# The norm of queries and keys as jobs of the fused stage, with 32-row sums and one joint root, and the next up tile ahead of a gated MLP's down tiles

**Profile.** One profiled execution on the slowest core, in us unless ns is written; L12 is line 12 of the kernel. 1 busy time (PEld: TensorE's weight loads), 2 busy tenths in 40 slices (PEclk: granted clock), 3 DMA queues, 4 the chain that ended last, 5 costly groups with the idle time before them and its releaser, 6 DMA issues. The chain is left out here.

```text
span 4761.0 us, 47348 instructions
## 1 busy us (share of the span) xinstructions
PE 4461.9 (94%) x18304; PEld 2144.6 (45%) x18304; DVE 2742.8 (58%) x3995; ACT 900.9 (19%) x1438; POOL 399.9 (8%) x252
## 2 busy tenths in 40 slices
PE   8999998999999989999998989998899898999998
PEld 3444443344444434444563434443677443444443
DVE  7655774745555552243552665465576557776677
ACT  1003431200000100132323030122344311111011
POOL 1006421000000100000221010000000100000001
PEclk9999999999999999999998989999899899999999
DMA  3222213111111212212213212334331210111111
GB/s 112 71 82 88 75 54 128 63 43 44 44 45 44 85 71 92 81 45 74 85 43 137 100 44 106 118 116 149 97 82 42 84 60 31 49 44 45 44 42 55
DMA packets 165990, 347.26 MB, mean 73 GB/s; under 512 B 76855, under 2 KB 79303, under 8 KB 165512
## 3 DMA queue, kind: packets, MB, share of 16 engines
q1 hardware_dynamic: 153224, 308.97, 19.1%
q0 software_dynamic: 6784, 24.78, 1.5%
q10 hardware_dynamic: 5760, 10.49, 0.6%
HBM read 253.93 MB, written 90.24 MB: 72 GB/s over the span
## 5 line engine op out<-in xcount | busy, mean ns | idle before, releaser
L172 PE MATMUL mlp_bank<-mlp_u,mlp_s 128*128 128x512 f32 x808 | 354.5, 594 | 0.4 <-DVEq L297 0.4
L172 PE MATMUL p_bank<-p_t,p_s 128*128 128x512 f32 x672 | 296.3, 597 | 5.6 <-DVEq L1022 5.6
L172 PE MATMUL mlp_bank<-mlp_x,mlp_s 128*128 128x512 f32 x576 | 258.9, 592 | 0.0
L172 PEld LDWEIGHTS mlp_bank<-mlp_u,mlp_s 128*128 128x128 f32 x808 | 154.5, 191 | 196.3 <-issue 192.6
L277 ACT ACTIVATE mlp_p<-mlp_bank 128x512 f32<-128x512 f32 x70 | 41.4, 592 | 936.5 <-PE mlp_bank L172 897.9
L287 DVE TENSOR_TENSOR mlp_sum_u<-mlp_bank,mlp_p 128x512 f32<-128x512 f32 x70 | 48.4, 692 | 289.0 <-PE mlp_bank L172 274.3
L172 PEld LDWEIGHTS p_bank<-p_t,p_s 128*128 128x128 f32 x672 | 128.5, 192 | 168.9 <-issue 167.3
L172 PEld LDWEIGHTS mlp_bank<-mlp_x,mlp_s 128*128 128x128 f32 x576 | 109.4, 190 | 137.8 <-issue 134.2
L172 PE MATMUL mlp_bank<-stream_x,mlp_s 128*128 128x512 f32 x336 | 151.0, 592 | 0.0
L388 POOL TENSOR_TENSOR mlp_x<-mlp_x 128x1024 f32<-128x1024 f32 x2 | 5.2, 2613 | 1670.7 <-ACT mlp_x L375 1670.7
L277 ACT ACTIVATE p_p<-p_bank 128x512 f32<-128x512 f32 x30 | 17.9, 598 | 674.1 <-PE p_bank L172 640.9
(11 more groups left out here) (773 smaller groups left out, 8591.0 us busy)
## 6 DMA issues: line engine op xcount, KB each, us to landing
mlp_w<-in_w_up SPq DMA_DIRECT2D x38, 512.0 KB
proj<-p_ev SPq DMA_DIRECT2D x38, 512.0 KB, 3.6
tail_mlp_w<-in_w_up SPq DMA_DIRECT2D x22, 512.0 KB, 4.1
p_w<-in_w_out SPq DMA_DIRECT2D x16, 512.0 KB, 4.1
mid_mlp_w<-in_w_up SPq DMA_DIRECT2D x16, 512.0 KB, 4.3
mid_mlp_w<-in_w_down SPq DMA_DIRECT2D x16, 512.0 KB, 4.3
mlp_w<-in_w_down SPq DMA_DIRECT2D x16, 512.0 KB
p_w<-in_w_in SPq DMA_DIRECT2D x16, 512.0 KB, 5.5
```

The source lines that it names most:

```text
L172: mm = nc.tensor.matmul(self.bank[product - 1][:, :], lhs[:, p, :], rhs(name, p), start=p == 0, stop=p == kp - 1)
```

**Starting point.**

| what | value |
|---|---|
| time, median of 3 runs | 4757.77 us (4756.24 to 4762.59) |
| the profiled execution: time, span | 4762.8 us, 4761.0 us |
| PE (TensorE matmul) busy | 4461.9 us (94%) |
| DVE (VectorE) busy | 2742.8 us (58%) |
| ACT (ScalarE) busy | 900.9 us (19%) |
| POOL (GpSimd) busy | 399.9 us (8%) |
| granted TensorE clock, mean | 0.967 |

**Task.**

```python
def rmsnorm(x, w, eps=1e-6):
    return x * lax.rsqrt(jnp.mean(x * x, axis=-1, keepdims=True) + eps) * w

def fox_group(p, f_bias, q_norm_w, k_norm_w, o_norm_w):
    q, k, v, og, fl = jnp.split(p, [512, 1024, 1536, 2048], axis=-1)
    q = heads(rmsnorm(q.reshape(B, T, 8, 64), q_norm_w))
    k = heads(rmsnorm(k.reshape(B, T, 8, 64), k_norm_w))
    c = jnp.cumsum(log_sigmoid(fl + f_bias), axis=1)
    # per query block: softmax(q k^T / 8 + c_i - c_j, causal) v
    ...
    return rmsnorm(o.reshape(B, T, 8, 64), o_norm_w).reshape(B, T, 512) * sigmoid(og)

def rwkv7_group(p, ...):
    ...
    y = wkv7_scan(r, decay, k, v, -kk, kk * a)      # a recurrence over T, chunks of 64 in the kernel
    y = (y - mean(y)) * rsqrt(var(y) + 64e-5) * lnx_w + lnx_b
    return (y + bonus) * g

def conv_glu_ffn(h, w_up, conv_w, conv_b, w_down):  # 2816 hidden
    u = causal_depthwise_conv3(h @ w_up) + conv_b
    gate, val = jnp.split(u, 2, axis=-1)
    return (silu(gate) * val) @ w_down

def third_block(x, ...):
    p = rmsnorm(x, norm_mix_w) @ w_in
    x = x + concat([rwkv7_group(p[..., :1792], ...), fox_group(p[..., 1792:], ...)]) @ w_out
    x = x + conv_glu_ffn(rmsnorm(x, norm_ffn_w), ...)
    return rmsnorm(x, norm_final_w)
```

**Patch.** The stage `fqk` is gone. Its norm becomes jobs at the head of the fused stage's list: squares of queries on ScalarE and of keys on VectorE, the sums per head into four blocks of 32 rows (queries and keys, left and right half of time) of one 128x512 bank, one root over that whole bank, and sixteen spreads (`back`), each a 128-row by 512 matmul, interleaved with the recurrence. Queries and keys stay in SBUF; the forget gates' running sum is made at the head as well, and GpSimd issues its loads. GpSimd adds the causal mask to one 128x128 block at a time instead of whole rows. The other two calls of `compact_norm` use the same layout and one root for both groups, with the second group's squares on VectorE. In the gated MLP the first up tile of the next group stands ahead of the four down tiles, and its final product waits until they are read. In `rwin` one copy out of PSUM stands ahead of a square root.

```diff
+    if gated:
+        for n, job in enumerate(jobs):
+            if n and job[0] == "up" and job[2] == 0:
+                jobs.insert(n - KD // 2, jobs.pop(n))
...
+                def multiply(t):
+                    dve.wait_ge(sig_done, ups)
+                    ch.step(nc.vector.tensor_tensor(raw[0][:, :], raw[0][:, :], cv[0][:, :], ALU.mult))
+                    ch.step(nc.vector.tensor_tensor(U[:, t, :], raw[0][:, :], cv[1][:, :], ALU.mult))
...
+                        elif gated and o == KD // 2 - 1:
+                            multiply(0)
...
+                        if n == 0 or t:
+                            multiply(t)
...
@@ compact_norm @@
+    parts = [(gi, h) for gi in range(NG) for h in range(2)]
+    part_rows = [slice(64 * gi + 32 * h, 64 * gi + 32 * h + 32) for gi, h in parts]
+    same_eps = NG > 1 and groups[0]["eps"] == groups[1]["eps"]
...
+        sq = [[r.sb(f"sq{gi}{s}", [P, T]) for s in range(4 // NG)] for gi in range(NG)]
+        var, root, fix = (r.sb(n, [P, HT]) for n in ("var", "root", "fix"))
...
+        pick, back = r.sb("pick", [P, PER * 32]), r.sb("back", [P, len(parts), PER * P])
+        total = r.ps("total", [P, HT])
...
+                for j in range(PER):
+                    for gi in range(NG):
+                        pe.wait_ge(sq_ready[gi], j + 1)
+                    for h, cs in enumerate((LEFT, RIGHT)):
+                        for gi in range(NG):
+                            mm = nc.tensor.matmul(total[part_rows[2 * gi + h], :], pick[:, 32 * j:32 * j + 32],
+                                                  sq[gi][j % len(sq[gi])][:, cs], start=j == 0, stop=j == PER - 1)
+                    mm.then_inc(sq_used, 1)
...
+                pe.wait_ge(rstd_ready, 1)
+                for gi, j in keys:
+                    no = ring_no["back", gi, j]
+                    if no >= 2:
+                        pe.wait_ge(ring_free, no - 1)
+                    for h, cs in enumerate((LEFT, RIGHT)):
+                        mm = nc.tensor.matmul(ring[no % 2][:, cs], back[:, 2 * gi + h, j * P:(j + 1) * P], root[:, :],
+                                              start=True, stop=True)
+                    mm.then_inc(ring_done, 1)
...
+                for j in range(PER if NG > 1 else 0):
+                    x = x_of(1, j)
+                    await_x(dve, (1, j))
+                    if (1, j) in mean_order:
+                        no = ring_no["mean", 1, j]
+                        dve.wait_ge(ring_done, no + 1)
+                        nc.vector.scalar_tensor_tensor(x, ring[no % 2][:, :], -1.0 / width, x, ALU.mult, ALU.add).then_inc(centred, 1)
+                        dve.wait_ge(centred, j + 1)
+                        dve.sem_inc(ring_free, 1)
+                    if j >= len(sq[1]):
+                        dve.wait_ge(sq_used, j - len(sq[1]) + 1)
+                    nc.vector.tensor_tensor(sq[1][j % len(sq[1])][:, :], x, x, ALU.mult).then_inc(sq_ready[1], 1)
+                dve.wait_ge(sq_used, PER)
+                for gi in range(1 if same_eps else NG):
+                    some = slice(0, P) if same_eps else slice(64 * gi, 64 * gi + 64)
+                    ins = nc.vector.tensor_scalar(var[some, :], total[some, :], 1.0 / width, groups[gi]["eps"], ALU.mult, ALU.add)
+                ins.then_inc(var_ready, 1)
...
@@ rwkv_inputs, ScalarE @@
                     take_half(8 * j + 2)
+                    take_half(8 * j + 3)
                     act.wait_ge(inv_ready, j + 1)
                     nc.scalar.activation(Dd[:, :], Dd[:, :], ACT.Sqrt).then_inc(norm_ready, 1)
-                    take_half(8 * j + 3)
...
@@ norm_jobs, mix_jobs, rwkv_and_fox @@
+def norm_jobs():
+
+    first = [("biased",)]
+    first += [("square", j) for j in range(4)]
+    first += [("log_sigmoid",), ("var",), ("root",), ("sums",)]
+    return first, [("back", n, h) for n in range(len(QK_ORDER)) for h in range(2)]
...
+        if kind == "square":
+            return 16
+        if kind == "back":
+            return 8
+        if kind in ("biased", "log_sigmoid", "var", "sums", "root"):
+            return 0
...
+    lead, backs = norm_jobs()
+    a, b = rwkv_jobs(), lead + backs + fox_jobs()
+    FIRST, LAG = len(lead), 40
...
+        RING = [TP[:, :, :].rearrange("p t c -> p (t c)"), O[:, :]]
...
+                    if kind == "square":
+                        j = job[1]
+                        pe.wait_ge(picks_in, 16)
+                        pe.wait_ge(q_squared, j + 1)
+                        pe.wait_ge(k_squared, j + 1)
+                        for h in range(2):
+                            for g in range(2):
+                                rs = slice(64 * g + 32 * h, 64 * g + 32 * h + 32)
+                                mm = nc.tensor.matmul(S[0][rs, :], pick[:, 32 * j:32 * j + 32],
+                                                      Pr[2 * (j % 2) + g][:, h * HT:(h + 1) * HT], start=j == 0, stop=j == 3)
+                        mm.then_inc(sq_used, 1)
+                        return
+                    if kind == "back":
+                        n, h = job[1:]
+                        g, j = QK_ORDER[n]
+                        pe.wait_ge(backs_in, 64)
+                        pe.wait_ge(root_ready, 1)
+                        if n:
+                            pe.wait_ge(normed, 2 * n + h - 1)
+                        nc.tensor.matmul(RING[h], back[:, 2 * g + h, j * P:(j + 1) * P], root, start=True, stop=True)\
+                          .then_inc(ring_done, 1)
...
+                    if kind == "square":
+                        j = job[1]
+                        if j >= 2:
+                            act.wait_ge(sq_used, j - 1)
+                        nc.scalar.activation(Pr[2 * (j % 2)][:, :], QK[:, j, :], ACT.Square).then_inc(q_squared, 1)
+                    elif kind == "log_sigmoid":
+                        act.wait_ge(biased_f, 1)
+                        ach.step(nc.scalar.activation(fab, fx, ACT.Abs))
+                        ach.step(nc.scalar.activation(fab, fab, ACT.Exp, scale=-1.0))
+                        nc.scalar.activation(fab, fab, ACT.Ln, bias=1.0).then_inc(logged, 1)
+                    elif kind == "root":
+                        act.wait_ge(var_ready, 1)
+                        inverse_root(nc, ach, root, var, root_made)
...
+                    if kind == "biased":
+                        dve.wait_ge(f_in, 32)
+                        nc.vector.tensor_scalar(fx, fx, fb[:, 0:1], None, ALU.add).then_inc(biased_f, 1)
+                    elif kind == "square":
+                        j = job[1]
+                        if j >= 2:
+                            dve.wait_ge(sq_used, j - 1)
+                        nc.vector.tensor_tensor(Pr[2 * (j % 2) + 1][:, :], QK[:, 4 + j, :], QK[:, 4 + j, :], ALU.mult)\
+                          .then_inc(k_squared, 1)
+                    elif kind == "var":
+                        dve.wait_ge(sq_used, 4)
+                        nc.vector.tensor_scalar(var, S[0][:, :], 1.0 / HD, EPS, ALU.mult, ALU.add).then_inc(var_ready, 1)
+                    elif kind == "sums":
+                        dve.wait_ge(logged, 1)
+                        ch.step(nc.vector.tensor_scalar(fx, fx, 0.0, None, ALU.min))
+                        ch.step(nc.vector.tensor_tensor(fx, fx, fab, ALU.subtract))
+                        ch.step(nc.vector.tensor_tensor_scan(fc, ones[0:FH, 0:1].broadcast_to([FH, T]), fx, 0.0, ALU.mult, ALU.add))
+                        nc.vector.tensor_scalar(fab, fc, -1.0, None, ALU.mult).then_inc(fall_ready, 1)
+                    elif kind == "root":
+                        dve.wait_ge(var_ready, 1)
+                        dve.wait_ge(root_made, 1)
+                        newton(nc, ch, root, var, fix)
+                        dve.sem_inc(root_ready, 1)
+                    elif kind == "back":
+                        n, h = job[1:]
+                        g, j = QK_ORDER[n]
+                        x = QK[:, 4 * g + j, h * HT:(h + 1) * HT]
+                        dve.wait_ge(ring_done, 2 * n + h + 1)
+                        nc.vector.scalar_tensor_tensor(x, x, gain[:, 4 * g + j:4 * g + j + 1], RING[h], ALU.mult, ALU.mult)\
+                          .then_inc(normed, 1)
...
+                nc.gpsimd.memset(more[:, :, :], 0.0).then_inc(back_set, 1)
+                pool.wait_ge(back_set, 1)
+                for i in range(4):
+                    pool.dma_start(back[32 * i:32 * i + 8, i, :], back_in).then_inc(backs_in, 16)
+                first.zero(nc, pool)
+                pool.wait_ge(fall_ready, 1)
+                pool.dma_start(fall, fab).then_inc(fall_sent, 16)
+                pool.wait_ge(fall_sent, 16)
+                load_fall(0)
+                load_fall(1)
+                pool.wait_ge(consts_in, 16 * 4)
+                for u in range(FOX_UNITS):
+                    j, i = divmod(u, 8)
+                    if i == 0:
```

(143 more changed lines are left out.)

131 lines of the change are left out of this document (30 added, 101 removed).

**Effect.** The kernel now needs 1.0% less time.

| | before | after |
|---|---|---|
| time, median | 4757.77 us (3 runs) | 4710.59 us (4710.58 to 4719.86, 3 runs) |
| ratio to before | | 0.9898, 95% interval 0.9877 to 0.9919 |
| span of the profiled execution | 4761.0 us | 4708.8 us |
| PE, DVE, ACT, POOL busy | 4461.9, 2742.8, 900.9, 399.9 us | 4413.2, 2738.7, 884.5, 419.3 us |
| granted TensorE clock, mean | 0.967 | 0.973 |

The kernel is 47 us faster by the medians and 52 us by the two profiled executions. The traces of both, cut at the first instruction of each stage, put the 52.2 us where they came from. A minus is time lost.

What follows compares the result with a forecast made beforehand. TensorE was taken to bound the kernel, with gains only where it idles or runs at half clock. Terms of 29 less 14, 21, 4 and 4 us were summed to 43 us, giving 4715 us, range 4694 to 4740.

Steps and rivals of the forecast that it cites:

- the norm of queries and keys: Before the recurrence: 29 us won by an earlier first product, less 14 us for spreads moved into the fused stage.
- the gated MLP: Between groups TensorE waits for VectorE's last up tile; an up tile of the next group fills each gap: 21 us won.
- three parts of 15, 3 and 4: Gated MLP: estimated us of TensorE idle time and half clock around three slices between groups, each filled by an up tile.
- the head of the fused stage: From its start to the recurrence's first product: estimated 29 us instead of 58, so 29 us won.
- The failed term: Head of the fused stage: the sums of squares stay the matmuls that took 16.02 us.
- The spreads: Sixteen matmuls moved into the fused stage, where TensorE is busy 95.77 us of 100: cost about 14 to 16 us.
- spreads that delay the recurrence's dependent products by 60 us: Fused stage: spreads and diagonal pieces delay those products, giving 4775 us; chance of a slower kernel 0.03.
- The norm in the tail: One root instead of two, with VectorE taking four squares in exchange: 4 us won.
- The other norm and the moved copy: The remaining norm and the copy moved in the recurrence's inputs: 4 us won together.

**Why the prediction was right in sum, and where its terms were off.**

The kernel went from 4757.8 to 4710.6 us; 4715 had been forecast, with a gain of 43 us (the terms as they stood make 44: 15 for the norm of queries and keys, 21 for the gated MLP, whose three parts of 15, 3 and 4 make 22, and 4 + 4 for the rest). The main cause is the norm of queries and keys moved into the fused stage: with that part alone the kernel took 4736.1 us against 4761.9, 25.8 us less. The second is the up tile ahead of the down tiles: with the old order put back the changed kernel took 4732.8 us, and the traces put 18.4 us of the difference into the gated MLP. The rest is one other norm (`hgn`), 9.8 us, and smaller gains and losses. That the sum came within 4 us of the medians is partly luck: the head of the fused stage gained 8 us more than its term and `hgn` more than its share, while the moved copy lost 3.4 us and the gated MLP was 2 us short. By the two profiled executions, 52 us apart, the sum is 9 us too low.

**The head of the fused stage was forecast at 29 us and took 21.0.** It had taken 57.9 with its own stage: 27.7 of that were the spreads, 16.0 the sums, 10.7 store, barrier and reload. The failed term is the sums of squares. The prediction kept 16 us for them because the number of matmuls stays the same; they took 5.8 us. With 128 instead of 32 columns of weights in each, all writing the same 128 rows, they took 15.7 us, and the first product came 9.8 us later. The number of columns is not it: with 8 columns, all for the same rows, they had taken 16.0 us before. The four matmuls of a tile write 32 partitions each, from 0, 32, 64 and 96 of one bank, and run side by side; the kernel before had all of them write partitions 0 to 7, one after another. The Trainium skill, in "TensorE: Matmul & The Clock Gate", "Measured speedup vs the span model", gives 2.38 times for three matmuls of 32 columns at once, and its section "What picks the tile position" says that the output's start partition chooses the columns. The trace agrees: for four at once it is 15.7 us against 5.8, 2.7 times.

**The spreads were forecast at 14 us in the fused stage, and cost 12 to 15.** The stage got 14.7 us longer from its first product on, 12.1 in the kernel with the fused norm alone, and TensorE's busy time rose by 18.3 and 15.7 us. The prediction had named spreads that delay the recurrence's dependent products by 60 us as the way to a slower kernel; TensorE's idle time there fell from 30.6 to 27.0 us instead. The prediction saw the gain of the move in the barrier, the second root, the store and the reload. The spreads alone make 13 to 16 us of it: in their own stage they had taken 27.7 us, 24.7 of them TensorE's time, mostly at clock 0.50, and beside the recurrence, at clock 0.98, they cost 12 to 15. Net, this part was put at 15 us and gave 22 to 26.

**The gated MLP was forecast at 21 us and gave 18.9**, or 18.4 against the run with the old order; three traces with the new order have 841.1 to 843.1 us from its start, three with the old one 856.7 to 860.0, so the gain is 14 to 19 us. The idle time went as forecast: one wait of 8.7 us and two smaller ones disappeared, 13.8 us in all, and the clock that had been 0.50 over 12 us stayed at 1.00. The term was somewhat too large. What stays at the first end of a group are two waits for a bank, 3.5 us, which had been 3.7 us before the change too: the up tile doesn't touch them.

**The norm in the tail was forecast at 4 us and gave 5.6 (3 to 8 over all traces), but not for the reason given.** The next stage took 1.7 us more; its first matmuls took 10.1 us instead of 8.7. Up to the first spread the norm is no faster (27.3 us against 27.0), so the saved root is not gained there. Nor is it gained behind: the second root of before was made while TensorE went on with its spreads, 24 records in 21.31 us without a pause. What got shorter is the spreads themselves (timeline of the kernel before, then after):

```profile
3766.67 21.31 PE L1194 MATMUL lfn_ring<-lfn_root,lfn_back 8*128 8x512 f32 x24 [6.06 <-DVEq L1307]
```

```profile
3737.56 12.23 PE L1225 MATMUL lfn_ring<-lfn_root,lfn_back 128*128 128x512 f32 x24 [13.37 <-issue]
```

The first ran at clock 0.50 from end to end. The second began at 0.50 too and had 1.00 from 3742 us on. Over all six traces these 24 records took 21.31 us in both kernels with the old norm and 12.2 to 13.5 us in the four with the new one. At the faster pace a second root on VectorE might have held the spreads up; no run tried that. The joint root there costs what it costs because GpSimd works beside it: its three steps on 128x512 took 2.7 us each, and 0.69 us each at the head of the fused stage, where GpSimd is idle. The kernel before shows it within one norm: a step of the first root took up to 3.25 us beside GpSimd, one of the second 1.21 us after GpSimd had ended.

```profile
3729.18 2.74 DVE L99 TENSOR_TENSOR lfn_fix<-lfn_root 128x512 f32<-128x512 f32 x1 [3.53 <-ACT lfn_root L94]
...
3731.95 2.71 DVE L100 SCALAR_TENSOR_TENSOR lfn_fix<-lfn_fix,lfn_var 128x512 f32<-128x512 f32 x1
...
3734.69 2.71 DVE L101 SCALAR_TENSOR_TENSOR lfn_root<-lfn_fix,lfn_root 128x512 f32<-128x512 f32 x1
```

The Trainium skill says in "SBUF — State Buffer", "SBUF: two separate sides", that a VectorE operation with two SBUF inputs and a GpSimd operation that reads SBUF take one shared pair of ports in turns, for a whole instruction; by that rule the trace agrees, since each of those steps is as long as a GpSimd operation of the same stretch (2.3 to 2.5 us) and a bit more. The lines are the timeline of the changed kernel's tail norm.

**The other norm and the moved copy were forecast at 4 us together; they were 9.8 and -3.4.** Both were mis-sized, and the errors offset each other. In `hgn` the spreads start 35.3 us after the stage's start instead of 39.1, and from there the clock decides. Busy time by stretch of that stage, first of the kernel before, then after:

```profile
2562.00:2578.70 16.70, 13.41 (x24) 5.56 (x24) 7.98 (x7) 10.70 (x10) 12.26 (x6) 0.81 0.96 380
2578.70:2592.00 13.30, 13.29 (x19) 5.14 (x20) 4.22 (x6) 0.00 (x0) 0.00 (x0) 0.62 0.00 1
```

```profile
2559.80:2573.90 14.10, 12.29 (x25) 5.15 (x25) 6.94 (x7) 9.84 (x10) 11.94 (x5) 0.87 1.03 406
2573.90:2587.00 13.10, 13.10 (x31) 5.92 (x32) 6.64 (x9) 0.00 (x0) 0.00 (x0) 1.00 0.19 75
```

Before, TensorE had waited 2.69 us for the root and then ran at a mean clock of 0.62; after, it waited 1.74 us and ran at 1.00, and did 31 matmul records in 13.1 us instead of 19 in 13.3. All four traces with the changed norm show spreads with a median record of 592 ns there, both traces with the old one 874 ns. Two things differ, and no run changed one alone: the wait, and the spreads, which had 8 rows of weights before and have 128 now. The other two norms of the kernel before speak for the spreads: 21.31 us of 8-row spreads without a pause stayed at 0.50 in the tail, and in the norm of queries and keys the clock fell from 1.00 to 0.50 while they ran (0.65 from 3315 to 3318 us, with TensorE busy for all of the 3 us). Which of the two it was in `hgn` stays open. The moved copy had been put down as a small gain because TensorE waited for such copies. Those waits went away, but TensorE waited at the next block's first product instead, 8.0 us in three times, and the stage got 3.4 us longer. With the copy put back it took 281.5 us, what it had taken before; over six traces it is 281.5 us three times without the move and 284.7 to 292.3 with it. The profile names a DMA as the releaser of those new waits; which of the loads ends them was not tried.

**What to carry to other kernels.**

When a matmul needs few output rows, look at which partitions it writes: four 32-row blocks of one bank, each with its own 32 columns of weights, turned 15.7 us of sums into 5.8 with the same number of instructions. Price a stage that only prepares data by the whole stretch between the neighbours' useful work and look at the clock in it (57.9 us here, 27.7 of them spreads, mostly at clock 0.50), and price what moves into a busy stage at its TensorE time at the clock of that stage (12 to 15 us here). At a hand-over where TensorE waits for VectorE, a job of the next group that doesn't depend on the wait fills the gap and keeps the clock at its upper level; a copy moved out of one short wait into another brought nothing here and cost 3.4 us.

**What the runs showed of the hardware that was not expected.**

- Matmuls of 32 output rows in four different column blocks overlapped: 32 records took 5.8 us at the head of the fused stage and 15.7 us with 128 columns each. In `lfn` 16 records took 1.92 us, and in `hgn`, where only two blocks are used, 4 records took 1.92 us at clock 0.50.
- Spreads with 8 rows of weights ran at clock 0.50 for 21.31 us on end in `lfn`, in two kernels; with 128 rows they began at 0.50 and had 1.00 after about 4 us. Whether the rows are the cause was not tried alone.
- A square of 128x1024 on ScalarE took 1.06 us and on VectorE 1.23 us, so two engines can share them evenly.
- GpSimd's mask additions on 128x128 took 0.45 us each and 27.7 us in all (of the 32.8 us that it was busy), against 18.8 us for whole rows; no wait of TensorE in the list of that stage names them.
